# Attention with the row maximum alone in the queries' rows, outputs scaled by the inverse sum, and a third buffer of queries and keys

**Trace summary.** The page is one execution under the profiler, slowest core; times in us unless marked ns, Lnnn a source line. Parts: engine busy times, 40 slices in busy tenths (PEclk is TensorE's granted clock), DMA queues, the critical chain, the costliest instruction groups (busy, mean ns, idle before and its releaser), DMA issues.

```text
span 2334.3 us, 21364 instructions
## 1 busy us (share of the span) xinstructions
PE 2027.5 (87%) x7978; PEld 1027.3 (44%) x7978; DVE 685.7 (29%) x1260; ACT 390.8 (17%) x664; POOL 78.9 (3%) x82
## 2 busy tenths in 40 slices
PE   6999898888773999999999999999988978788881
PEld 4553235554432666656554555444454322222220
DVE  3326424221213355555542223000152111111104
ACT  2435533000001122232211001000000000000000
POOL 0001010200001000000000000000001000000001
PEclk9999998899886999999999999999988999998996
DMA  7705013599995311111212112222239999999993
GB/s 223 219 32 156 0 54 130 205 416 420 419 375 180 96 53 51 50 54 50 72 63 80 62 44 90 72 72 72 108 123 349 375 426 427 426 427 426 426 415 120
DMA packets 185634, 458.57 MB, mean 196 GB/s; under 512 B 30575, under 2 KB 134767, under 8 KB 159468
## 3 DMA queue, kind: packets, MB, share of 16 engines
q1 hardware_dynamic: 171980, 441.77, 50.3%
q0 software_dynamic: 7424, 16.06, 1.9%
q10 hardware_dynamic: 6176, 0.02, 0.1%
HBM read 434.34 MB, written 32.60 MB: 200 GB/s over the span
## 4 chain that ended last, share of the span: by engine, by line
issue 35%; PE 32%; DMA 23%; DVE 5%; SPq 2%; POOL 1%; ACT 1%; DVEq 0%; POOLq 0%; ACTq 0%
DMA stream<-in_w 12%; PE bank L1440 8%; DMA y_rows<-work 8%; PE bank L1307 6%; PE bank L1320 2%; PE bank L1445 2%; PE bank L375 2%; PE bank L1308 2%; PE bank L1482 2%; PE bank L417 1%; SPq L1222 1%; PE bank L398 1%; PE bank L445 1%; PE bank L1523 1%; PE bank L379 1%
## 5 line engine op out<-in xcount | busy, mean ns | idle before, releaser
L1307 PE MATMUL bank<-stream,work 128*64 128x256 f32 (+1 forms) x1072 | 379.7, 513 | 72.2 <-DMA stream<-in_w 57.8
L1308 PE MATMUL bank<-stream,work 128*64 128x256 f32 (+1 forms) x1072 | 380.0, 513 | 0.0
L1307 PEld LDWEIGHTS bank<-stream,work 128*64 128x64 f32 x1072 | 151.4, 144 | 240.6 <-issue 167.1
L1440 PE MATMUL bank<-hT,stream 128*128 128x512 f32 x512 | 230.4, 593 | 1.7 <-DVE hT L937 1.7
L1320 PE MATMUL bank<-stream,work 128*64 128x512 f32 x736 | 191.2, 673 | 39.7 <-DVE work L1394 39.7
L1308 PEld LDWEIGHTS bank<-stream,work 128*64 128x64 f32 x1072 | 151.3, 144 | 49.8 <-issue 33.9
L1737 PE MATMUL bank<-hT,stream 128*128 128x512 f32 x384 | 167.8, 592 | 0.0
L1391 DVE TENSOR_TENSOR work<-bank,work 64x256 f32<-64x256 f32 (+1 forms) x68 | 37.6, 554 | 343.4 <-ACT work L1363 343.1
L1440 PEld LDWEIGHTS bank<-hT,stream 128*128 128x128 f32 x512 | 93.4, 190 | 99.9 <-issue 98.0
L1320 PEld LDWEIGHTS bank<-stream,work 128*64 128x64 f32 x736 | 59.8, 153 | 144.5 <-issue 119.0
L1398 DVE COPY work<-bank 128x512 f32<-128x512 f32 x34 | 23.5, 692 | 326.2 <-DMA y_rows<-work 173.8
(11 more groups left out here) (304 smaller groups left out, 2363.4 us busy)
## 6 DMA issues: line engine op xcount, KB each, us to landing
stream<-in_w SPq DMA_DIRECT2D x99, 2048.0 KB, 20.1
stream<-in_w_in SPq DMA_DIRECT2D x68, 512.0 KB, 4.2
stream<-in_w_gate SPq DMA_DIRECT2D x34, 1024.0 KB, 12.6
stream<-in_w_up SPq DMA_DIRECT2D x34, 1024.0 KB, 17.9
stream<-in_w_down SPq DMA_DIRECT2D x26, 1024.0 KB, 22.8
y_rows<-work SPq DMA_DIRECT2D x136, 128.0 KB, 10.9
stream<-in_w_in SPq DMA_DIRECT2D x16, 1024.0 KB, 5.4
stream<-in_w_out SPq DMA_DIRECT2D x2, 4096.0 KB, 15.7
```

Of the source, the lines that this page charges most:

```text
L1307: pe.matmul(bank[2 + s][other:other + 64, 0:m.ff], tokens, m.wg[slot][:, k, :], start=k == 0, stop=k == KD - 1)
L1308: last = pe.matmul(bank[2 + s][mine:mine + 64, 0:m.ff], tokens, m.wu[slot][:, k, :], start=k == 0, stop=k == KD - 1)
L1440: last = pe.matmul(bank[4 + c % 2][:, :], w_hg[:, c, k, :], hT[:, k, :], start=k == 0, stop=k == KD - 1)
```

**Timings so far.**

| what | before |
|---|---|
| device time, median of 3 runs (lowest to highest) | 2334.12 us (2333.61 to 2334.74) |
| the profiled execution: its time, its span | 2336.16 us, 2334.3 us |
| busy over the span: TensorE, VectorE, ScalarE, GpSimd | 2027.5 us (87%), 685.7 (29%), 390.8 (17%), 78.9 (3%) |
| TensorE in 209.5 to 222.6 us, a stretch inside a pair's loop: busy, granted clock | 13.04 of 13.10 us, 1.00 |
| TensorE in 343 to 381 us, output projection | 38.00 of 38.00 us, 1.00 |
| TensorE in 381 to 447 us, norm, router and sorting of tokens | 48.59 of 66.00 us, 0.76 |

**Reference program.**

```python
def rmsnorm(x, g):
    y = x * lax.rsqrt(jnp.mean(x * x, axis=-1, keepdims=True) + EPS)
    return y * g

# heads A (8 heads of 64): bias by distance and reach, softmax over the keys
s = einsum('hqd,hkd->hqk', q, k) * 64 ** -0.5 + bias
o_a = einsum('hqk,hkd->hqd', softmax(s, axis=-1), v)
# heads B (8 heads): 64 plain and 32 rotated dimensions, the rotated keys shared by all heads
s = (einsum('hqd,hkd->hqk', q_nope, k_nope) + einsum('hqd,kd->hqk', q_rope, k_rope)) * 96 ** -0.5
o_b = einsum('hqk,hkd->hqd', softmax(s, axis=-1), v)
x = x + concat(rmsnorm(o_a, g_out_a), rmsnorm(o_b, g_out_b)) @ w_out
t = rmsnorm(x, g_ffn_norm)      # then the router and the experts read t
...
```

**Modification.** The extra rows of the queries hold minus the maximum alone, which is there as soon as the last scores are reduced. Outputs are then unnormalised: the sums are inverted (`invert`), turned (`sums`), placed (`place_sums`), spread over the 64 partitions of each head by a product with a constant of zeros and ones (`spread_sums`), and the outputs are multiplied by them (`scale_outputs`). The buffers of queries and keys become three for kind B, so that a pair's queries and keys are made during an earlier pair's loop; the keys of kind B are copied by ScalarE (`keys_b`, `share_keys`) in place of VectorE. The norm ahead of routing uses a square root and a reciprocal in place of a logarithm and an exponential, its table loaded ahead. The logits of tile 2 come ahead of the turning of tile 3. One expert's weight load waits for the turned scores of pair 5.

```diff
+        sel = work[:, at:at + P]
+        sum_rows = rope_q[0:36, :]
+        qbuf = [qb[:, 0], qb[:, 1], stream[:, 0:2 * SEQ].rearrange("p (j n) -> p j n", j=2)]
+        kbuf = [kb[:, 0], kb[:, 1], stream[:, 2 * SEQ:4 * SEQ].rearrange("p (j n) -> p j n", j=2)]
+        BUFFER = (0, 1, 0, 1, 0, 2, 1, 0)
...
             def rows(p):
-                pe.wait_ge(neg_ready, p + 1)
+                pe.wait_ge(biased, 8 * p + 8)
                 for j in range(2):
-                    last = pe.transpose(bank[j][0:NT, 0:P], neg_lse[:, NT * j:NT * j + NT], ident[:, :])
-                last.then_inc(rows_done, 1)
+                    last = pe.transpose(bank[j][0:NT, 0:P], nmax[:, NT * j:NT * j + NT], ident[:, :])
+                last.then_inc(turned_rows, 1)
+            def sums(p):
+                pe.wait_ge(sums_ready, 2 * p + 1)
+                pe.wait_ge(o_ready, p)
...
+                for j in range(2):
+                    last = pe.transpose(bank[5][0:NT, j * P:(j + 1) * P], rinv[:, NT * j:NT * j + NT], ident[:, :])
+                last.then_inc(turned_rows, 1)
+            def spread_sums(p):
+                pe.wait_ge(sums_ready, 2 * p + 2)
+                pe.matmul(bank[5][:, :], sel[0:36, :], sum_rows, start=True, stop=True).then_inc(turned_rows, 1)
...
                     scores(p + 1, i)
+                    if p == PAIRS - 1 and i < 2:
+                        up_queries(p + 2, i)
+                        if i:
+                            up_keys(p + 2)
+                    if PAIRS <= p < LAST - 1 and i == 0:
+                        up_keys(p + 2)
                     if p == PAIRS and i == 2:
                         sum_squares(0)
+                    if i == 2:
+                        sums(p)
+                spread_sums(p)
...
-                elif p < LAST - 1:
+                elif p < LAST - 2:
+                    values(p, NT - 1)
                     for j in range(2):
-                        up_queries(p + 2, j)
+                        up_queries(p + 3, j)
                     rows(p + 1)
+                elif p == LAST - 2:
                     values(p, NT - 1)
-                    up_keys(p + 2)
-                else:
...
                     out_project(0, 0, 0)
+                    rows(p + 1)
+                else:
                     values(p, NT - 1)
+                    out_project(0, 1, 0)
                     rows(p + 1)
-                    out_project(0, 1, 0)
...
             logits_pe(pe, 1)
+            logits_pe(pe, 2)
             turn_rows_pe(pe, NT - 1)
-            logits_pe(pe, 2)
             logits_pe(pe, 3)
...
-            def negate_lse(p):
-                dve.wait_ge(ln_done, p + 1)
-                dve.wait_ge(biased, 8 * p + 8)
-                dve.tensor_tensor(neg_lse[:, :], nmax[:, :], lnl[:, :], ALU.subtract).then_inc(neg_ready, 1)
+            def invert(p):
+                dve.wait_ge(exp_done, 8 * p + 8)
+                dve.reciprocal(rinv[:, :], rsum[:, p % 2, :]).then_inc(sums_ready, 1)
+            def place_sums(p):
+                dve.wait_ge(turned_rows, 3 * p + 2)
+                for j in range(2):
+                    last = dve.tensor_tensor(sum_rows[32 * j:32 * j + NT, :].rearrange("p (a b) -> p a b", a=NT),
+                                             bank[5][0:NT, j * P:(j + 1) * P].unsqueeze(1).to_broadcast([NT, NT, P]),
+                                             ident[0:NT, 0:NT].unsqueeze(2).to_broadcast([NT, NT, P]), ALU.mult)
+                last.then_inc(sums_ready, 1)
+            def scale_outputs(p):
+                dve.wait_ge(out_copied, p + 1)
+                dve.wait_ge(turned_rows, 3 * p + 3)
+                dve.tensor_tensor(outT[:, p, :], outT[:, p, :], bank[5][:, :], ALU.mult).then_inc(o_ready, 1)
...
             for p in range(LAST):
                 for i in range(NT):
                     if is_a(p):
                         biased_turned(p, i)
                     biased_scores(p + 1, i)
+                    if i == 0:
+                        invert(p)
+                    if PAIRS - 1 <= p < LAST - 1 and i < 2:
+                        rotate_queries(p + 2, i)
                     if p == PAIRS + 1:
                         normalise_branch(0, i)
-                negate_lse(p + 1)
+                    if i == 2:
+                        place_sums(p)
...
-                elif p < LAST - 1:
-                    rotate_queries(p + 2, 0)
-                    place_rows(p + 1)
...
-                    rotate_queries(p + 2, 1)
-                    keys(p + 2)
                 else:
                     place_rows(p + 1)
+                    scale_outputs(p)
+            invert(LAST)
+            place_sums(LAST)
+            scale_outputs(LAST)
...
+            def keys_b(p):
+                act.wait_ge(up_done, 3 * (p - PAIRS) + 3)
+                for j in range(2):
+                    last = act.activation(kbuf[BUFFER[p]][0:NOPE, j, :], bank[5][64 * j:64 * j + NOPE, :], ACT.Copy)
+                last.then_inc(k_ready, 1)
+            def share_keys(p):
...
+                for j in range(2):
+                    last = act.activation(kbuf[BUFFER[p]][64:96, j, :], kb[64:96, 0, j, :], ACT.Copy)
+                last.then_inc(shared, 1)
...
-            def logs(p):
-                act.wait_ge(exp_done, 8 * p + 8)
-                if p:
-                    act.wait_ge(neg_ready, p)
-                act.activation(lnl[:, :], rsum[:, :], ACT.Ln).then_inc(ln_done, 1)
...
+            act.activation(rsum[:, 0, 0:1], ones[:, 0:1], ACT.Sqrt)
             for i in range(NT):
                 act.wait_ge(x1_ready, 2 * i + 2)
                 act.activation(junk, xres[:, i, :], ACT.Square, accum_out=stat[:, i:i + 1]).then_inc(*act_own.up())
                 act.wait_ge(*act_own.now())
-                power(stat[:, i:i + 1], stat[:, i:i + 1], 1.0 / D, h2_root)
+                act.activation(stat[:, i:i + 1], stat[:, i:i + 1], ACT.Sqrt, scale=1.0 / D, bias=eps[:, 0:1]).then_inc(h2_root, 1)
...
             sp.wait_ge(up_done, 3 * PAIRS)
+            sp.wait_ge(st_done, 8 * (LAST - 1))
             load_expert(sp, moe1, 1, 1)
...
                 dve.wait_ge(h2_root, i + 1)
+                dve.reciprocal(stat[:, i:i + 1], stat[:, i:i + 1]).then_inc(*dve_own.up())
+                dve.wait_ge(*dve_own.now())
                 dve.tensor_scalar(moe1.x_rows[:, i, :], xres[:, i, :], stat[:, i:i + 1], None, ALU.mult).then_inc(normed, 1)
```

More of the change, by code:

```diff
@@ L322, in build @@
         proj_done, q_ready, k_ready, v_ready = (sem(n) for n in ("proj_done", "q_ready", "k_ready", "v_ready"))
-        (s_done, biased, exp_done, ln_done, neg_ready, rows_done, row_ready, st_done, added, pt_ready, av_done, o_ready) = (
-            sem(n) for n in ("s_done", "biased", "exp_done", "ln_done", "neg_ready", "rows_done", "row_ready", "st_done", "added",
+        (s_done, biased, exp_done, sums_ready, out_copied, shared, turned_rows, row_ready, st_done, added,
+         pt_ready, av_done, o_ready) = (
+            sem(n) for n in ("s_done", "biased", "exp_done", "sums_ready", "out_copied", "shared", "turned_rows", "row_ready", "st_done", "added",
                              "pt_ready", "av_done", "o_ready"))
@@ L371, in project @@
                         pe.wait_ge(c_ready, NT)
+                    if c == 2 and p >= 2:
+                        pe.wait_ge(o_ready, p - 1)
                 w = w_pair[p % 2]
@@ L393, in scores @@
                         pe.wait_ge(row_ready, 2 * p)
+                    if BUFFER[p] and not is_a(p):
+                        pe.wait_ge(shared, 2 * (p - PAIRS))
                 for j in range(2):
@@ L397, in scores @@
                     r = s_rows(p, j)
-                    pe.matmul(bank[j][:, :], qb[r, p % 2, j, i * P:(i + 1) * P], kb[r, p % 2, j, :], start=True,
+                    pe.matmul(bank[j][:, :], qbuf[BUFFER[p]][r, j, i * P:(i + 1) * P], kbuf[BUFFER[p]][r, j, :], start=True,
                               stop=True).then_inc(s_done, 1)
             def rows(p):
-                pe.wait_ge(neg_ready, p + 1)
+                pe.wait_ge(biased, 8 * p + 8)
                 for j in range(2):
-                    last = pe.transpose(bank[j][0:NT, 0:P], neg_lse[:, NT * j:NT * j + NT], ident[:, :])
-                last.then_inc(rows_done, 1)
+                    last = pe.transpose(bank[j][0:NT, 0:P], nmax[:, NT * j:NT * j + NT], ident[:, :])
[3 more added lines that the diff above has]
+                pe.wait_ge(o_ready, p)
+                pe.wait_ge(v_ready, min(p + 2, PAIRS))
+                if p >= PAIRS - 1:
+                    pe.wait_ge(k_ready, min(p + 3, 2 * PAIRS))
+                for j in range(2):
[4 more added lines that the diff above has]
+                pe.matmul(bank[5][:, :], sel[0:36, :], sum_rows, start=True, stop=True).then_inc(turned_rows, 1)
             def turned_scores(p, i):
@@ L416, in turned_scores @@
                     r = st_rows(p, j)
```

(64 more changed lines are left out.)

26 lines of the change are left out of this document (15 added, 11 removed).

**Forecast.** TensorE was taken to set the attention's pace while it has work, losing time between head pairs. Gaps, clock and first turn -21, sums +10, norm -3 gave -14 us: 2320 us, 2309 to 2329 in 8 cases of 10.

**Outcome.** Run time went down by 0.63%.

The changed kernel takes 2320.7 us (median of four runs, 2319.45 to 2322.42) against 2334.43 us of the kernel before: 13.7 us less, ratio 0.9937 with a 95% interval of 0.992 to 0.9955. The profiled execution took 2321.1 us, its span is 2319.2 us, 15.1 us under that of before.

What follows compares the result with a forecast made beforehand.

Steps and rivals of the forecast that it cites:

- Gaps and clock: Attention, turns between head pairs: 17.4 us of TensorE idling and about 7 us of half-clock restarts would be given back.
- 6 us of bubbles: Later turns between head pairs: about 1.5 us of TensorE idling left at each, 6 us in all.
- The first row turn: Attention, first turning of the extra rows: would get 3 us shorter.
- The work of the sums: TensorE in attention: four short transposes and one 512-column product add about 1.2 us a pair, 9 to 10 us for eight.
- The norm ahead of routing: Last tile's norm before routing: two table loads (2.6 us) and the slow clock behind them removed, 3 us back.
- The gain was to stay through the expert part: Expert weights, streamed after the attention and norm: would start earlier by the same amount, so the gain stays.
- norm and start terms: Norm ahead of routing, 3 us back, and first turning of the extra rows in attention, 3 us shorter.

**Why the prediction was right, and where a term was not.**

The prediction was 2320 us, with 2309 to 2329 as the range; 2320.7 was measured. The direction and the mechanism were right. The main cause of the 13.7 us: between two head pairs TensorE no longer runs dry. Its idle time over the attention fell from 19.6 to 6.7 us, its granted clock in that stretch rose from 0.96 to 1.00, and this paid for 9.3 us of new products and left the attention 11.9 us shorter. That the sum came out within 1 us is partly luck: single terms were off by 1 to 3 us, and one gain was not in it.

- Gaps and clock were put at 17.4 + 7 us, less 6 us of bubbles. Measured are 12.9 us less idling over the attention (against 11.4 expected at these turns), and about 8.4 us from the clock: busy time rose by 0.9 us where the new work is 9.3. In three further kernels with the same attention the idling is the same, and the clock gave 6.4 to 7.1 us. Each later turn idles 0.8 us, not the 1.5 allowed. Both terms were right within 2 us.
- The first row turn was to get 3 us shorter. It got 0.6 us shorter (from the last projection products ahead of it to the first turned scores, 4.83 us and 5.39 before). The step that failed: the exponentials and the logarithm there ran beside the projection of the next pair, which kept TensorE busy until 0.4 us before the old rows were ready. A chain's length was counted where only its idle end is worth anything.
- The work of the sums, put at 9 to 10 us and paid where TensorE is full, was right: 8 x 1.17 us (with two transpose records a pair, not four). A kernel with the spread product issued twice reached the end of the attention 7.0 us later, against 7.6 for eight more products.
- The norm ahead of routing was to give 3 us back. By itself it gave 2.8: with the old norm put back into the changed kernel, the way from the output projection to the first expert product took 88.2 us instead of 85.4. But it took 85.8 in the kernel before, so only 0.4 us were left. The term that was mis-sized stood at nothing: the same diff issues the logits of tile 2 ahead of the turning of tile 3, which then waits behind them, and with the old norm this new order costs 2.4 us (88.2 against 85.8). TensorE ran the last logits at half clock in all three. With the square root and the old order the way took 80.3 us, 5.1 less than in the changed kernel, but there these logits ran at full clock. A kernel with the new order in which they did so too, the one with the third buffer alone, took 81.6. So 1.3 of the 5.1 us are the order's and 3.8 the clock's, and that the order sets the clock is not shown. In the whole time 0.9 us of the 5.1 showed.
- The gain was to stay through the expert part. It did: the stream of expert weights went on 14.0 us earlier, of which 11.9 come from the attention, 0.4 from the norm, and 1.7 from the first expert products, which ran at half clock in the profile of before (5.4 us from the first product to the weights' issue) and at full clock after (3.8). This last part was not in the sum; it offset the missing norm and start terms, and it is not the change's to claim: among the eight kernels that were run, four showed the short time and four the long one, and kernels with the change showed either.

The prediction counted the two halves of the change, rows without the logarithm and the third buffer, as one sum. The runs show that they compete for the same gaps. Against the kernel before, the attention ended 13.8 us earlier with the third buffer alone (the logarithm kept and the sums gone), 7.8 us earlier with the maximum alone and two buffers (the sums paid), and 11.9 with both. What one half closes the other no longer finds. Once a later pair's queries are there to be computed at a turn, TensorE has 4.6 us of products in which the logarithm's chain runs hidden. From pair 3 on the maximum alone then shortens no wait: the spread product, 1.17 us a pair, only fills 1.6 us that TensorE would otherwise idle for other reasons. Its uses are the first turn (0.6 us) and that of pair 2, where the logarithm's chain still shows (4.9 us against the changed kernel, slow clock included, and 3.4 to 3.5 against three others with the same attention). In the whole time the third buffer alone took 2313.7 us, 7.0 us less than both halves, and the maximum alone 2326.5, with intervals that overlap the changed kernel's. Of the 7.0 us, 1.9 are there at the end of the attention; the other 5 came after it, where the two kernels are the same (logits at full clock, and a stream of weights 3.6 us shorter), and are not shown to be the sums' doing.

Where the profile and the Trainium skill meet: "ScalarE: Activation LUTs", section "Table sets: the hidden batching unit", has one table load for a logarithm followed by an exponential, since one set holds both. In the trace of the kernel before each of the two had a load of its own, 1.28 us each, at every tile of the norm; here the measurement decides, and the square root, with its table loaded ahead, shows none between the tiles.

**What to carry to other kernels.**

Two ways to close the same gap don't add up: size each one alone, on the gap that the other leaves, before paying work for both. A chain that gets shorter is worth only the idle time at its end, and what it hides behind has to be read from the busiest engine's timeline; work put on that engine is paid, but for what falls into its idle time. When a wait is removed, look at the order of what stood behind it: a product issued ahead of a ready one can take the gain back. Before a difference between two traces is put down to an order, compare the granted clock in both, and look for a run in which the same order had the other clock.

**What the runs showed of the hardware.**

The same instructions ran at either clock level from one kernel to the next. Up to the end of the attention four of the kernels (the changed one, and those with the old order of logits, with later weight loads and with the old norm) are the same, and from the first scores to that end they took 265.9, 267.4, 267.3 and 267.2 us, in this order. In the first two the difference lies at the turn of pair 2: behind 1.87 us of idling, the eight records that make the values of heads B took 4.1 us in one, at a granted clock of 1.00, and 5.5 in the other, at 0.68. In the logits ahead of routing, behind the same pause of 0.1 us, the kernel with the third buffer alone stayed at 1.00 and four kernels with the same code fell to 0.50: 54.4 us from the output projection to the last logits in one, 57.8 to 58.4 in the four. And from the first expert product to the next issue of weights it took 3.8 us in four of the eight kernels and 5.2 to 5.5 in the other four, with records of 0.38 us or 0.63, at the full 2.4 GHz or mostly at 1.2, after the same 1.38 us of waiting. The first lines of the expert products after, and with the logits in the old order:

```profile
416.62 0.38 PE L1381 MATMUL bank<-stream,work 128*64 128x256 f32 x1
```

```profile
412.86 0.63 PE L1381 MATMUL bank<-stream,work 128*64 128x256 f32 x1
```

The Trainium skill, "TensorE: Matmul & The Clock Gate", section "What's actually happening", says that the default is throttled and that activity releases it, and warns that the number of slow products at a kernel's start differs between runs of one kernel. These traces show the like in the middle of a kernel, from one kernel to the next, with 1.4 to 1.7 us at the values and the expert products and 3.4 to 3.9 at the logits. A difference of that size between two profiles is not evidence for a change.

What stays open: behind the weights' issue the stream took 239 to 244 us in the eight kernels, from that issue to the last two of a down projection, and why the kernels with later loads and with the old norm needed 3.5 to 7 us more from there to the next stage (331.8 and 331.9 us, 324.9 to 328.3 in the others) was not found.
